# Reordered gating, panel loads, residual rows and retention terms in a four-layer trunk

**Trace summary.** One profiled execution on the slowest core, in us unless ns is written; L12 is line 12 of the kernel. 1 busy time (PEld: TensorE's weight loads), 2 busy tenths in 40 slices (PEclk: granted clock), 3 DMA queues, 4 the chain that ended last, 5 costly groups with the idle time before them and its releaser, 6 DMA issues. The chain is left out here.

```text
span 1451.4 us, 18128 instructions
## 1 busy us (share of the span) xinstructions
PE 1372.9 (95%) x6705; PEld 729.7 (50%) x6705; DVE 749.0 (52%) x1860; ACT 307.6 (21%) x697; POOL 92.2 (6%) x102
## 2 busy tenths in 40 slices
PE   5998999999889999999999999999999899899996
PEld 2335544544366443556666666446443346555442
DVE  1154363654446544766676666206543657146445
ACT  2204413100143111611111111014010306241101
POOL 0000001000120001000000000010000110010003
PEclk9999999999999999999999999999999999999998
DMA  9988986999699997845556556157999951047995
GB/s 380 402 336 335 421 325 238 394 424 420 238 358 389 423 423 260 294 139 166 162 177 188 163 171 216 65 225 269 421 423 395 343 225 66 4 198 303 422 423 201
DMA packets 123972, 414.55 MB, mean 286 GB/s; under 512 B 7440, under 2 KB 63600, under 8 KB 89840
## 3 DMA queue, kind: packets, MB, share of 16 engines
q1 hardware_dynamic: 108512, 374.93, 66.5%
q10 hardware_dynamic: 11920, 25.94, 4.8%
q0 software_dynamic: 3456, 12.58, 2.5%
HBM read 391.89 MB, written 21.53 MB: 285 GB/s over the span
## 5 line engine op out<-in xcount | busy, mean ns | idle before, releaser
L1370 PE MATMUL bank<-gate_up_weights,hT_gathered 128*64 128x512 f32 (+1 forms) x1248 | 255.5, 599 | 3.4 <-DMA gate_up_weights<-in_gate_up_halves 3.4
L1133 PE MATMUL bank<-panel,hT 128*128 128x512 f32 x384 | 166.3, 592 | 0.6 <-DVE hT L1622 0.6
L1370 PEld LDWEIGHTS bank<-gate_up_weights,hT_gathered 128*64 128x64 f32 (+1 forms) x1248 | 81.6, 132 | 159.9 <-issue 159.4
L1385 PE MATMUL bank<-down_weights,actT 128*64 128x512 f32 (+1 forms) x640 | 131.5, 598 | 2.0 <-ACT actT L2781 1.9
L1917 DVE SCALAR_TENSOR_TENSOR ada_sums<-panel,cond_columns,ada_sums 128x384 f32<-128x384 f32 x224 | 121.2, 610 | 0.0
L1133 PEld LDWEIGHTS bank<-panel,hT 128*128 128x128 f32 x384 | 72.8, 190 | 88.7 <-issue 87.9
L2775 ACT ACTIVATE silu<-bank 128x256 f32<-128x256 f32 x36 | 13.9, 385 | 387.3 <-PE bank L1370 387.3
L786 PE MATMUL bank<-panel,oT 128*128 128x512 f32 x192 | 84.3, 595 | 1.3 <-ACT oT L2616 0.7
L2247 DVE TENSOR_TENSOR y_rows<-bank,gate_of_slot 128x512 f32<-128x512 f32 x64 | 44.3, 692 | 68.5 <-PE bank L1385 68.5
L1385 PEld LDWEIGHTS bank<-down_weights,actT 128*64 128x64 f32 (+1 forms) x640 | 37.7, 131 | 70.6 <-issue 63.5
L1664 DVE TENSOR_TENSOR residual_term<-bank,mixer_gate 128x512 f32<-128x512 f32 x24 | 16.4, 690 | 100.8 <-PE bank L786 41.2
(11 more groups left out here) (423 smaller groups left out, 1912.0 us busy)
## 6 DMA issues: line engine op xcount, KB each, us to landing
gate_up_weights<-in_gate_up_halves SPq DMA_DIRECT2D x126, 1024.0 KB, 13.4
down_weights<-in_down_rows SPq DMA_DIRECT2D x59, 1024.0 KB, 14.5
panel<-in_ada_panels SPq DMA_DIRECT2D x54, 1024.0 KB
panel<-in_w_ada SPq DMA_DIRECT2D x16, 1536.0 KB
ada_panel_third<-in_ada_panels SPq DMA_DIRECT2D x18, 1024.0 KB
y_by_slot<-y_rows ACTq DMA_DIRECT2D x32, 512.0 KB, 8.0
panel<-in_ret_w_in SPq DMA_DIRECT2D x15, 1024.0 KB
panel<-in_attn_w_qkv SPq DMA_DIRECT2D x4, 2048.0 KB
```

The source lines that it names most:

```text
L1133: last = PE.matmul(ps[t][:], hT[:, k, t * 128:(t + 1) * 128], panel[f % 2][:, k, :], start=k == 0, stop=k == KD - 1)
L1370: last = PE.matmul(ps[2][width * s:width * s + width, :], hT_of(k)[:, width * s:width * s + width], early_half[:, k] if early and s == 0 a ...
L1385: last = PE.matmul(ps[6 + half][width * s:width * s + width, :], actT[:, c, width * s:width * s + width], dn_ring[w][:, half, c, :], start ...
```

**Starting point.**

- median of 3 runs: 1462.2 us (1456.86 to 1465.32)
- profiled execution: 1453.25 us, span 1451.4 us
- TensorE busy: 1372.9 us (95%)
- VectorE busy: 749.0 us (52%)
- ScalarE busy: 307.6 us (21%)
- GpSimd busy: 92.2 us (6%)
- DMA: 414.55 MB, mean 286 GB/s
- granted TensorE clock: 0.99

**Reference program.**

```python
for i in range(DEPTH):
    mp, ms = adaln(c_ctx, w_ada[i]), adaln(c, w_ada[i])      # six vectors of 1024 each
    h = modulate(rmsnorm(x, norm1[i]), m[0], m[1])
    y = attention(h) | pool(h) | retention(h, state)         # by i % 3
    x = x + m[2] * y
    h = modulate(rmsnorm(x, norm2[i]), m[3], m[4])
    x = x + m[5] * moe(h)                                    # two experts of a token's group
y = rmsnorm(x, norm_f)
```

**Change tried.** In layer 0's attention three static products (12, 13, 14) stand ahead of the wait for the last gate column, where two stood behind it; product 15 moves ahead of the first head's turn, and head 0 keeps one woven product. The loads of the two attention output panels (f + 3 and f + 4 in the queue) move from between modulation panels 10 and 11, and 13 and 14, to behind panels 18 and 22. In layer 3 the first half of the first qkv panel waits for the last row's down weights, not for the gather of residual row 1. In retention, panel terms 5 to 9 of each head move from ahead of the turned queries and keys to behind the state update. In the last expert row of layers 0 and 1, the second half of the gated result comes ahead of residual row 1. The load of the tables of the next mixer moves to the end of the layer, behind a wait for residual row 1. In the tail, the third tile's first residual row is scaled ahead of tile 0's squares and added ahead of tile 0's root.

```diff
-    woven = ((15, 16), (17, 18), (19,), (20, 21), (22,), (23,), (24,), (25,))
+    woven = ((16,), (17, 18), (19,), (20, 21), (22,), (23,), (24,), (25,))
...
         for st in range(9):
-            if st % 3 == 2:
-                load_next(f + 2 + st // 3)
+            if st == 2:
+                load_next(f + 2)
             load_ada(6 + st)
         for idx in range(15, WOVEN):
             load_ada(idx)
+            if idx in (18, 22):
+                load_next(f + 3 + (idx - 18) // 4)
...
                 if l % 3 == 0:
-                    sp.wait_ge(sem("y_gathered1"), 16 * l)
+                    sp.wait_ge(sem("rest_dn_landed"), 32 * l)
                 load_first_half(sp, f, l, 0)
...
+            for idx in range(WIDE_P, WIDE_P + 3):
+                pe_static_product(pe, idx)
             pe.wait_ge(sem("gate_bc"), 8)
-            pe_static_product(pe, WIDE_P)
-            pe_static_product(pe, WIDE_P + 1)
...
         if l == 0:
-            pe_static_product(pe, 14)
+            pe_static_product(pe, WIDE_P + 3)
...
-                panel_terms(h, 4, 10)
+                panel_terms(h, 4, 5)
                 dve.wait_ge(sem("ret_T_ps"), h + 1)
...
                     .then_inc(sem("ret_mid"), 1)
+                panel_terms(h, 5, 10)
...
-            for what, half in (("t0", "y0", "t1", "y1"), ("t0", "y0", "t1", "y1"), ("y0", "t0", "y1", "t1"), ("t0", "y0", "y1", "t1"))[l]:
+            for what, half in ("y0", "t0", "y1", "t1") if l == 2 else ("t0", "y0", "y1", "t1"):
...
-            if q == PAIRS and l % 2 == 0:
-                e.wait_ge(sem("row_gather"), piece_count(l, DUOS, PIECES - 1))
-                if l:
-                    late_tables()
-                else:
-                    e.dma_start(pool_m[:], A["k_pool"]).then_inc(sem("table_landed"), 16)
...
             more_quads(e, more, passes, l)
-        square(2 * depth, 0)
-        for a in range(2):
+            if l % 2 == 0:
+                e.wait_ge(sem("row_gather"), piece_count(l, DUOS, PIECES - 1))
+                e.wait_ge(sem("y_gathered1"), 16 * (l + 1))
+                if l:
+                    late_tables()
+                else:
+                    e.dma_start(pool_m[:], A["k_pool"]).then_inc(sem("table_landed"), 16)
+
+        def third_scaled(a):
             e.wait_ge(sem(f"y_gathered{4 + a}"), 16 * depth)
             S.activation(ytok[4 + a], ytok[4 + a], ACT.Copy, scale=rt[:, 405 + 3 * a:406 + 3 * a]).then_inc(sem("y_scaled"), 1)
+
+        third_scaled(0)
+        square(2 * depth, 0)
+        third_scaled(1)
...
+        third_rows(0)
         inverse_root(2 * depth, 0)
-        third_rows()
+        third_rows(1)
```

More of the change, by code:

```diff
@@ L2878, in combine, with third_rows @@
                     .then_inc(sem(f"y_gathered{i}"), 16)
-        def third_rows():
+        def third_rows(a):
             t = TILES - 1
[L2883 to L2891, removed]
+            if a == 0:
+                pool.wait_ge(sem("y_used"), 2 * TILES * (depth - 1) + 1)
+                pool.wait_ge(sem("quads_done"), depth)
+            pool.wait_ge(sem("y_scaled"), a + 1)
+            for half in range(2):
+                o = slice(half * 512, half * 512 + 512)
+                if a:
+                    pool.wait_ge(sem("y_added"), half + 1)
+                G.tensor_tensor(x[:, t, o], x[:, t, o], ytok[4 + a][:, o], ALU.add).then_inc(sem("y_added"), 1)
         G.memset(tmp[:], 0.0).then_inc(sem("cleared"), 1)
```

**After the run.** Change in run time: +0.33%.

The changed kernel takes 1462.81 us (median of 20 runs, 1459.06 to 1464.5), the kernel before 1456.33 us (median of 20 runs on the same chips, 1447.6 to 1465.32; the first three alone had given 1462.2). The ratio is 1.0033 with a 95% interval of 1.0019 to 1.0048: slower by 4.8 us, between 2.8 and 7.0 (the two medians themselves differ by 6.5 us). The forecast was 3 us faster.

A forecast was written before the change was run, and what follows sets the result against it. TensorE, busy 95% of the span, was taken as the bound, so only its gaps and the serial tail count. Gains of about -7 us and +4 us in layer 0's attention gave about -3 us net: 1459 us, range 1452 to 1466 us.

The forecast's parts named there:

- the term, +4 us: Layer 0's attention: output panels queued in a full DMA stream lengthen TensorE's panel waits; cost taken as +4 us.
- the 4 to 6 us forecast: Layer 0's attention: TensorE's 4.1 us of waits for modulation panels should grow by 4 to 6 us.
- 4 us of slack: Layer 0's attention: the last woven panels seem to have some 4 us to spare, taken off the 10 us of added loading.
- The passage from layer 0 to layer 1: After the last expert row: second half ahead of the second residual row cuts the scatter's 4.7 us wait, about -2 us.
- Retention -2.7 us: First retention head: five panel terms of about 0.61 us fill the 3.0 us wait for VectorE, about -2.7 us.
- layer 3's first load -1.5 us: Layer 3's first qkv panel, late by 2.6 us: its first half no longer waits for a gather, about -1.5 us.
- The tail -1 us: Tail: the third tile's first residual row no longer sits behind a root of 1.54 us, about -1 us.
- The third product of the gating: Layer 0's gating: fills two gaps of about 1 us, but the stream cannot use it while it waits for panels.

**Why the prediction was wrong.**

**The main cause of the measured outcome: loads moved from slack into a full stream.** The two 2 MB output panels of layer 0's attention were moved behind modulation panels 18 and 22. Putting only that back takes the kernel from 1462.8 to 1456.5 us (ratio to before 0.9994 instead of 1.0033, 5.7 us); moving only these loads in the kernel before makes it 13.7 us slower (1472.4 us). The forecast had this mechanism and the right place: waits for the modulation panels behind the moved ones. TensorE waits 6.0 us for panel 19 and 4.1 us for panel 23. What failed is the size of the term, +4 us, for the whole cost in layer 0's attention: the first output projection starts 9.9 us later than before (6.2 and 6.7 in two other profiles with the same attention in layer 0), and the stretch from the first scores to it grew by 8.9 us (71.05 against 62.17; by 8.0 in the two others). In the times alone, 5.7 us with about 3 either way, the term would not stand out. Two things were wrong in it:

- The price of a wait was taken as its length. The waits grew by 7.2 us (10.1 among the heads, 2.9 before; by 5.9 in the two other profiles), which is near the 4 to 6 us forecast. But around the 6.0 us the granted clock fell to 0.66 over 10 us. After that wait the next 16 matmuls took 3.42 us instead of 1.92, after the 4.1 us they took 3.64 and the seven behind them 1.72 instead of 0.98: 4.0 us more at the slower clock (3.42 + 3.64 + 1.72 against 1.92 + 1.92 + 0.98), which stood in the sum at nothing. The Trainium skill, "TensorE: Matmul & The Clock Gate", Part 1, says that the engine's clock is gated to half when it has been idle; these rows agree, at 1.8 and 1.9 times.
- The forecast looked for the lateness at the last panels, less 4 us of slack for which it named no row. The first wait comes at panel 19, in the middle of the heads. The 10 us from 120 to 130 us in which the DMA engines ran at 0.40 (142 instead of 417 GB/s) were missed: with the output panels gone from there the queue held only modulation panels, and stood up to 15.4 us for a buffer that TensorE had not yet freed. The room that the panels left had been a standstill too: in the kernel before the queue waited 15.1 us ahead of each of them for its buffer.

**The passage from layer 0 to layer 1: forecast about -2 us, measured a loss.** This step of the forecast has the wrong sign. It took the scatter's 4.7 us of waiting (the scatter adds the last expert row's results to the residual) for a gain and left out of its sum the load of the pooling table, which the same change moves. The scatter's wait did go (0.4 us is left), but TensorE then stood 5.2 us for the pooling table, issued 4.6 us later than before against the gather of the same residual row, and ran the 32 matmuls on it in 7.09 us instead of 3.68. From the scatter to the second group on the table it is 17.5 us instead of 15.4. Putting the table back alone did not help (1464.0 us, ratio 1.0052): tile 0's second residual row was then used late in its place, 10.5 us after its gather was issued instead of 5.7, and TensorE stood 6.1 us for tile 0's scaled rows. With the table and the old order of the last row both put back the time fell, by 4.2 us beside the kernel with the loads put back (1453.2 against 1456.5 us; about 3 us either way), of which the profiles show 2.1. The rule that failed is to count a wait on a full DMA stream as TensorE's to save: here the table, or with the table ahead the gather, came last and set the start of layer 1. The Trainium skill, "DMA: Bandwidth & Descriptors", section "Issuing engines are not separate DMA queues", says that transfers started by any engine share the same 16 DMA engines and interleave. The runs agree: the table goes out from ScalarE's queue, the panels from SyncE's, the gathers from GpSimd's, the DMA share is 1.01 from 395 to 405 us, and the table landed 10.4 us after its issue instead of 6.5.

**Retention -2.7 us and layer 3's first load -1.5 us: right.** The lag against the kernel before falls from 14.17 to 11.21 us at the first retention head, 2.96 us, and it falls by 1.9 us at layer 3's first projection. These two parts alone, in the kernel before, gave 1448.8 us, 9.3 us faster (ratio 0.9936, 0.9923 to 0.9948), so the gains were undersized, not missing. The trace of that kernel shows 3.8 us of it at the two waits and 5.1 from the first retention head to the end; where the rest lies is open, and part of it goes with a granted clock of 0.989 instead of 0.985.

**The tail -1 us: wrong in sign.** Tile 0's root did wait behind other work, but the new order puts ScalarE on the gather of the third tile's first row, which was used 6.2 us after its gather was issued, 1.5 us after tile 0's rows were ready (1444.28 against 1442.76 us), and tile 0's squares behind it. GpSimd's first addition of that row then took 3.47 us instead of 2.49. From the gain matmuls to the end: 15.4 us instead of 14.1, and 14.1 again with the tail alone put back. In the times this 1 us does not show (1462.1 against 1462.8 us).

**The third product of the gating: taken as worth nothing while the panels are late.** With the late loads it does help: the loads alone, moved in the kernel before, cost 12.8 us at the first output projection, the whole change 9.9 (6.2 and 6.7 in the two other profiles). With the loads in their old place it waits 5.0 us for panel 14, which stands behind an output panel. With retention and layer 3 changed, adding the products' order and the tail cost 4.2 us in time, about 3 us either way, of which the tail is about 1. The rest is not isolated, and the profiles do not show it in layer 0: with the old loads the first output projection starts at 193.38 us in the new order of the products and at 193.62 in the old one.

Put one behind the other, the parts measure -9.3 us for retention and layer 3, +4.2 for the products' order and the tail, +4.2 for the passage to layer 1 and +5.7 for the loads. The direction was wrong because the passage to layer 1 was counted as a gain and lost time, and because the slower clock was missing from the price of the loads. The range of 1452 to 1466 us held the time with luck: the forecast started from 1462.2 us, the median of the first three runs of the kernel before, and 20 runs put that at 1456.3; and the gains of retention and layer 3, larger than forecast, made up for part of the losses.

**What to carry to other kernels.**

In the kernel before, the two output panels, loaded early in stretches where the DMA engines had room, made TensorE wait for no panel there; before moving such a load, ask what would be loaded in its place, and if every other load waits for a buffer, the room is lost. When a wait on a full stream is closed, look for the transfer that now comes last, and count every transfer that the change moves, not only those in the engine order. And a long stop of TensorE is priced with the matmuls behind it at the slower clock, not with its length alone.

**What was not expected of the hardware.**

The granted TensorE clock fell after some of the waits. Stretches of 10 us in the changed kernel around the wait for panel 19, and of 10 us behind the wait for the pooling table (columns as in the stretches above):

```profile
155.00:165.00 10.00, 5.44 (x35) 2.68 (x36) 1.13 (x5) 2.56 (x8) 0.00 (x0) 0.66 1.02 424
...
405.00:415.00 10.00, 9.22 (x42) 9.22 (x43) 6.30 (x12) 3.96 (x9) 0.55 (x1) 0.50 1.04 403
```

The second is half of the full clock, 1.2 GHz of 2.4, in a stretch that counts as 92% busy: the busy share does not show it, the granted clock and the duration of one matmul do.
